# A hybrid attention and Fourier block on eight cores: a ring of five score banks, one bank of products, and one plan of side work

**Profiler page.** One profiled execution on the slowest core, in us unless ns is written; L12 is line 12 of the kernel. 1 busy time (PEld: TensorE's weight loads), 2 busy tenths in 40 slices (PEclk: granted clock), 3 DMA queues, 4 the chain that ended last, 5 costly groups with the idle time before them and its releaser, 6 DMA issues.

```text
span 981.7 us, 18190 instructions; the slowest of 8 cores (970.9 to 981.7 us)
## 1 busy us (share of the span) xinstructions
PE 885.1 (90%) x6413; PEld 449.9 (46%) x6519; DVE 332.8 (34%) x551; ACT 467.3 (48%) x639; POOL 185.6 (19%) x206
## 2 busy tenths in 40 slices
PE   1656888799999999999989999999999999999997
PEld 1323433456555555555544444444444444444443
DVE  1234675735333354445463411121111211111112
ACT  3046764778999999999843411111111111111111
POOL 3222321100000022233233311002232000000332
PEclk9967999879999999999999999999999999999999
DMA  9974914981050532222182987929433433430342
GB/s 173 163 199 140 206 38 66 157 152 59 30 92 2 133 78 72 87 87 72 59 173 77 171 145 121 176 31 144 127 109 106 67 62 60 71 44 1 86 121 94
DMA packets 55062, 99.37 MB, mean 101 GB/s; under 512 B 3376, under 2 KB 32560, under 8 KB 54848
## 3 DMA queue, kind: packets, MB, share of 16 engines
q0 software_dynamic: 37792, 46.47, 31.1%
q1 hardware_dynamic: 17184, 51.73, 17.0%
HBM read 125.58 MB, written 16.78 MB: 145 GB/s over the span
## 4 chain that ended last, share of the span: by engine, by line
PE 72%; ACT 13%; DMA 5%; issue 5%; DVE 3%; POOL 1%; ACTq 0%; DVEq 0%; POOLq 0%; another core or an unknown queue 0%; SPq 0%
PE ps L789 15%; PE ps L776 15%; PE ps L771 15%; ACT PT L902 12%; PE ps L557 9%; DMA wsh<-w_ada 5%; PE ps L452 5%; PE ps L713 4%; PE ps L668 2%; PE ps L741 1%; PE ps L756 1%; PE ps L652 1%; PE ps L515 1%; DVE p7t L1157 0%; PE ps L521 0%
## 5 line engine op out<-in xcount | busy, mean ns | idle before, releaser
L902 ACT ACTIVATE PT<-ps 128x1024 bf16<-128x1024 f32 x288 | 285.3, 1022 | 29.6 <-PE ps L557 19.0
L557 PE MATMUL ps<-QT,KT 96*128 96x512 bf16 x512 | 157.1, 389 | 14.0 <-ACT PT L902 7.4
L771 PE MATMUL ps<-h2T,wst 128*128 128x512 bf16 x689 | 164.7, 379 | 2.9 <-ACT sg L919 1.3
L776 PE MATMUL ps<-h2T,wst 128*128 128x512 bf16 x689 | 165.0, 379 | 1.0 <-DVE act L1244 0.2
L919 ACT ACTIVATE sg<-ps 128x512 f32<-128x512 f32 x88 | 52.5, 597 | 219.9 <-PE ps L771 219.9
L789 PE MATMUL ps<-wd,act 128*128 128x512 bf16 x690 | 151.5, 379 | 3.0 <-DVE act L1244 2.3
L713 PEld LDWEIGHTS ps<-Vt,PT 128*128 128x128 bf16 x2304 | 110.5, 98 | 68.9 <-issue 6.2
L1244 DVE TENSOR_TENSOR act<-sg,ps 128x512 bf16<-128x512 f32 x88 | 60.4, 687 | 216.3 <-PE ps L776 213.5
L713 PE MATMUL ps<-Vt,PT 128*128 128x65 bf16 x2304 | 119.0, 195 | 0.7 <-ACT PT L902 0.7
L789 PEld LDWEIGHTS ps<-wd,act 128*128 128x128 bf16 x704 | 68.7, 98 | 85.8 <-issue 3.2
L776 PEld LDWEIGHTS ps<-h2T,wst 128*128 128x128 bf16 x704 | 68.8, 98 | 83.5 <-issue 0.7
(11 more groups left out here) (176 smaller groups left out, 736.4 us busy)
## 6 DMA issues: line engine op xcount, KB each, us to landing
wst<-w_gate POOLq DMA_DIRECT2D x10, 1024.0 KB, 9.5
wst<-w_up POOLq DMA_DIRECT2D x10, 1024.0 KB, 14.2
xst<-x SPq DMA_DIRECT2D x16, 512.0 KB, 7.0
wring<-w_ada POOLq DMA_DIRECT2D x4, 2048.0 KB, 19.8
p7x<-x SPq DMA_DIRECT2D x16, 512.0 KB, 4.2
x1s<-p7x SPq DMA_DIRECT2D x16, 512.0 KB, 2.9
p7x<-x1s SPq DMA_DIRECT2D x16, 512.0 KB, 5.3
out<-p7x SPq DMA_DIRECT2D x15, 512.0 KB, 3.9
```

The costliest lines, as they stand in the source:

```text
L557: m = e.matmul(pb(sb + j), lhsT=k_of(h, kt), rhs=QTl[tq][0:96, h, :], start=True, stop=True)
L771: m = e.matmul(pb(6), lhsT=wst[k % 2][0][:, kc, fi * 128:(fi + 1) * 128], rhs=h2T[:, kc, tok:tok + 512], start=kc == 0, stop=kc == 7)
L776: m = e.matmul(pb(7), lhsT=wst[k % 2][1][:, kc, fi * 128:(fi + 1) * 128], rhs=h2T[:, kc, tok:tok + 512], start=kc == 0, stop=kc == 7)
L902: e.activation(out=PT[i % 3][:], in_=pb2((i % 2) * 2), func=AF.Exp).then_inc(a_exp, 1)
```

**Old kernel.**

| what | before |
|---|---|
| median (lowest, highest) of 3 runs | 982.91 us (977.55, 1087.14) |
| profiled execution: its time, span of its slowest core | 983.33 us, 981.7 us |
| PE busy, whole span | 885.1 us (90%) |
| ACT busy, whole span | 467.3 us (48%) |
| DVE busy, whole span | 332.8 us (34%) |
| share of the chain of waits: exponentials (L902), scores (L557), products (L713) | 12%, 9%, 4% |
| mean granted TensorE clock, 170 to 250 us / 250 to 520 us | 0.87 / 1.00 |

**Reference program.**

```python
h_lat = modulate(rms_norm(x, g_pre_mix[l]), sh_m, sc_m)          # x: 2048 x 1024 per core
u_f, q_a, kv_a, kr_raw = jnp.split(h_lat @ w_in[l], [512, 768, 896], axis=-1)
...                                                               # 8 heads, 96-wide queries and keys, 64-wide values
s = einsum('bqhd,bkhd->bhqk', qn_b, k_nope) + einsum('bqhr,bkr->bhqk', qr_b, k_rope)
p = jax.nn.softmax(s * scale, axis=-1)                            # 2048 queries, 256 + 2048 keys
attn_l = einsum('bhqk,bkhd->bqhd', p, v)
four_l = fourier_mix(u_f, w_fourier[l])                           # real part of a 2-D DFT, then a map per group
y_lat = concatenate([four_l, attn_l], axis=-1) @ w_out[l]
x = x + gt_m * rms_norm(y_lat, g_post_mix[l])
h2 = modulate(rms_norm(x, g_pre_ffn[l]), sh_f, sc_f)
x = x + gt_f * rms_norm(swiglu(h2, w_gate[l], w_up[l], w_down[l]), g_post_ffn[l])
# all shifts, scales and gates come from silu(c) @ w_ada[l] + b_ada[l]
```

**Modification.** The 576 score tiles go round a ring of five banks (0 to 4), in groups of 2, 2 and 1: 346 exponentials instead of 288. The scores run three groups ahead, two before. There are three probability buffers for groups of two and two for single tiles. All products use bank 5; the matmul with zeros that cleared a product bank is gone. Products of a new unit are held back until the next group's exponential is done, behind its scores. Side work is one list of jobs cut into pieces; a plan deals it out at 0.28 us for each pair of tiles, in alternating banks 6 and 7, the heads' transposes among it. One semaphore counts the jobs done by TensorE, one those that VectorE evicted. The output projection's eviction is now two of 512 columns. The w_ada ring has two buffers, loaded in another order. Waits on the front's last evictions that stood at iteration 9 stand before the first product.

```diff
+GROUPS = [(5 * q + 2 * r, 2 if r < 2 else 1) for q in range(115) for r in range(3)] + [(575, 1)]
+NG = len(GROUPS)
-Y0, YSTEP, YLEN = 139, 13, 12
-ADA_AT = {2: 10, 3: 26}
-GATE_AT = {4: 18, 5: 52}
+RATE = 0.28
+def side_jobs():
+    jobs = [(("ada", 2), 10)] + [(("ch", ci), 26 + ci) for ci in range(17)]
+    jobs += [(("gate", 4, nh), 40) for nh in range(2)] + [(("gate", 5, nh), 54) for nh in range(2)]
+    pos = [(("pos", n, part), 0) for n in range(8) for part in range(2)]
+    jobs += pos[:8] + [(("ada", 3), 85)] + pos[8:] + [(("mid",), 0)] + [(("wfo", i), 102) for i in range(8)]
+    return jobs + [(("y", t, nh), 73 + 72 * (t // 4)) for t in range(NYA) for nh in range(2)]
+def side_plan():
...
+    for m, (n0, k) in enumerate(GROUPS):
+        i = n0 // 2
+        credit = min(credit + RATE * k / 2, 0.5)
+        while credit > 0.1:
+            if cur is None:
+                if heads and i >= 18 * (heads[0] + 1) + 1:
+                    job = ("heads", heads.pop(0))
+                elif queue and i >= queue[0][1]:
+                    job = queue.pop(0)[0]
...
     def pe(e):
+        def attend(m, j):
...
+            if kt == 0 and u:
+                e.wait_ge(v_att, u)
+            for qt in range(4):
+                s = e.matmul(psum[:, 5, qt * 65:(qt + 1) * 65], lhsT=pt_of(m)[:, j * 512 + qt * 128:j * 512 + (qt + 1) * 128],
+                             rhs=Vt[:, kt, h, 0:65], start=kt == 0 and qt == 0, stop=kt == 17 and qt == 3, skip_group_check=True)
...
+        def side(j, p):
+            job, b = SIDE[j], 6 + j % 2
+            if p == 0 and j >= 2:
+                e.wait_ge(v_side, j - 1)
...
-            e.wait_ge(a_exp, i + 1)
-            if i + 2 < NIT:
-                scores(i + 2)
-            if p == 0:
-                e.matmul(pb(4 + u % 2, 260), lhsT=zeros[:, 0:128], rhs=zeros[:], start=True, stop=False)
+        for m, (n0, k) in enumerate(GROUPS):
+            fresh = [j for j in range(k) if n0 + j and (n0 + j) % 18 == 0]
+            e.wait_ge(a_exp, m + 1)
+            if fresh:
+                for j in range(fresh[0]):
+                    attend(m, j)
+            if m + 3 < NG:
+                score(m + 3)
+            if held is not None:
+                for j in range(held, GROUPS[m - 1][1]):
+                    attend(m - 1, j)
+            held = fresh[0] if fresh else None
+            if not fresh:
+                for j in range(k):
+                    attend(m, j)
+            for j, piece in SIDE_PE[m]:
+                side(j, piece)
     def act(e):
-        for i in range(NIT):
-            e.wait_ge(p_s, i + 1)
-            if i >= 3:
-                e.wait_ge(p_pv, i - 2)
-            e.activation(out=PT[i % 3][:], in_=pb2((i % 2) * 2), func=AF.Exp).then_inc(a_exp, 1)
+        for m, (n0, k) in enumerate(GROUPS):
+            e.wait_ge(p_s, m + 1)
+            old = m - 6 if m % 3 == 2 else m - 4 - (m % 3 == 0 and m < NG - 1)
+            if old >= 0:
+                e.wait_ge(p_pv, old + 1)
+            e.activation(out=pt_of(m)[:], in_=psum[:, n0 % 5:n0 % 5 + k, :].rearrange("p a b -> p (a b)"), func=AF.Exp).then_inc(a_exp, 1)
     def dve(e):
+        for m, (n0, k) in enumerate(GROUPS):
+            if (n0 + k) // 18 > n0 // 18:
+                quotient(n0 // 18)
+            for j in SIDE_END[m]:
+                evict(j)
+            y_after(m)
```

More of the change, by code:

```diff
@@ L24, with group_of @@
 NIT = 9 * len(UNITS)
-CH0, DF0, WF0 = 34, 60, 130
-Y0, YSTEP, YLEN = 139, 13, 12
+GROUPS = [(5 * q + 2 * r, 2 if r < 2 else 1) for q in range(115) for r in range(3)] + [(575, 1)]
+NG = len(GROUPS)
+def group_of(tile):
+    return next(m for m, (n, k) in enumerate(GROUPS) if n <= tile < n + k)
 NYA = 11
-Y_AT = {t: Y0 + YSTEP * t for t in range(NYA)}
 ND = 12
-ADA_AT = {2: 10, 3: 26}
-GATE_AT = {4: 18, 5: 52}
+RATE = 0.28
 BLOCKS = [(hf, fb) for hf in range(2) for fb in range(6)]
@@ new lines, in pieces @@
+def pieces(job):
+    kind = job[0]
+    if kind == "ada":
+        return [0.24] * 8
+    if kind in ("gate", "y"):
+        return [0.216] * 8
+    if kind == "pos":
+        return [0.216] * (5 if job[2] == 0 and job[1] < 4 else 4)
+    return [0.6] if kind == "mid" else [0.23]
+def side_plan():
+    queue, order, slots, ends = side_jobs(), [], {m: [] for m in range(NG)}, {m: [] for m in range(NG)}
+    heads = list(range(15))
+    credit, cur = 0.0, None
+    for m, (n0, k) in enumerate(GROUPS):
[7 more added lines that the diff above has]
+                    job = queue.pop(0)[0]
+                else:
+                    break
+                cur = [len(order), 0, pieces(job)]
+                order.append(job)
+            j, p, cost = cur
+            slots[m].append((j, p))
+            credit -= cost[p]
+            cur[1] += 1
+            if cur[1] == len(cost):
+                ends[m].append(j)
+                cur = None
+    assert not queue and not heads and cur is None, (queue, heads, cur)
+    return order, slots, ends
@@ new lines, with y_steps @@
+SIDE, SIDE_PE, SIDE_END = side_plan()
+JOB = {job: j for j, job in enumerate(SIDE)}
+Y_END = {t: next(m for m in range(NG) if JOB["y", t, 1] in SIDE_END[m]) for t in range(NYA)}
+def y_steps():
+    ends = {group_of(18 * u + 17) for u in range(32)}
+    plan, free = {}, 0
+    for t in range(NYA):
+        m = max(Y_END[t], free)
+        for step, gap in (("ysq", 0), ("ysc", 3), ("xsq", 6), ("xsc", 3)):
+            m += gap
+            while m + 1 in ends or (m + 2 in ends and step != "xsc"):
+                m += 1
+            plan.setdefault(m, []).append((step, t))
+            if step == "xsq":
+                free = m
+    return plan
@@ L219, in build @@
     ropet = [T("ropet%d" % i, [128, 2, 512], F32, R8 + i * 4 * KB) for i in range(2)]
-    tmpb = [T("tmpb%d" % i, [128, 512], F32, R3 + (30 - 2 * i) * KB) for i in range(2)]
+    tmpb = [T("tmpb%d" % i, [128, 512], F32, R3 + (30 - 4 * i) * KB) for i in range(2)]
     QTl = [T("QT%d" % g, [128, 8, 512], BF16, R2 + g * 8 * KB) for g in range(4)]
@@ L359, in build @@
     l_rope = [sem("l_rope%d" % i) for i in range(2)]
-    l_wa = [sem("l_wa%d" % i) for i in range(3)]
+    l_wa = [sem("l_wa%d" % i) for i in range(2)]
     l_gate = [sem("l_gate%d" % i) for i in range(2)]
@@ L472, in pe @@
                 e.wait_ge(l_sc, 16)
-                ada_cols(0, wsc, range(8), bank[ev])
+                ada_cols(wsc, range(8), bank[ev]).then_inc(p_ada, 1)
             elif kind == "C":
@@ L476, in pe @@
                 freed(ev)
-                ada_cols(1, wsh, range(8), bank[ev])
+                ada_cols(wsh, range(8), bank[ev]).then_inc(p_ada, 1)
                 e.wait_ge(v_shb, 1)
@@ L542, in scores @@
                 e.wait_ge(l_kr, 64)
-            if i == 1:
+            if m == 1:
                 e.wait_ge(v_qn, 8)
[L545 to L660, removed]
-                        e.wait_ge(v_wfo, 8)
-                    elif i == at:
-                        e.wait_ge(v_yc, t)
-                    if i == at and t % 4 == 0:
-                        e.wait_ge(v_cat, t + 4)
-                    for n in range((i - at) * 16 // YLEN, (i - at + 1) * 16 // YLEN):
-                        nh, ch = n // 8, n % 8
-                        m = e.matmul(pb(6 + nh), lhsT=catT[:, ch, t * 128:(t + 1) * 128], rhs=wout[:, ch, nh * 512:(nh + 1) * 512], start=ch == 0, stop=ch == 7)
-                    if i == at + YLEN - 1:
-                        m.then_inc(p_y, 1)
@@ L672, in heads_out @@
-        def heads_out(k):
-            e.wait_ge(v_att, 2 * k + 2)
-            for qt in range(4):
-                m = e.transpose(out=atT[:, qt * 128:(qt + 1) * 128], in_=att[k % 2][:, qt, :], identity=ident[:])
-            m.then_inc(p_at, 1)
-        steps = positions()
-        scores(0)
-        scores(1)
-        for i in range(NIT):
-            u, p = i // 9, i % 9
-            h, tq = UNITS[u]
-            e.wait_ge(a_exp, i + 1)
-            if i + 2 < NIT:
-                scores(i + 2)
-            if i == 0:
-                e.wait_ge(v_kvn, 5)
+            if m == 2:
+                e.wait_ge(v_kvn, 5)
@@ new lines, in score @@
+            n0, k = GROUPS[m]
+            for j in range(k):
+                n = n0 + j
+                h, tq = UNITS[n // 18]
+                if n == 12:
+                    e.wait_ge(a_bk, 20)
+                    e.wait_ge(v_bk, 20)
+                    e.wait_ge(l_kr, 80)
+                if n % 144 == 0:
+                    e.wait_ge(a_bq, 4 * (tq + 1))
+                    e.wait_ge(v_bq, 4 * (tq + 1))
+                    e.wait_ge(l_rq, 64 * (tq + 1))
+                s = e.matmul(pb(n % 5), lhsT=k_of(h, n % 18), rhs=QTl[tq][0:96, h, :], start=True, stop=True)
@@ L690, in pe @@
+            s.then_inc(p_s, 1)
+        def attend(m, j):
+            n = GROUPS[m][0] + j
+            u, kt = n // 18, n % 18
+            h, tq = UNITS[u]
+            if n == 0:
                 e.wait_ge(a_bv, 7)
@@ L703, in pe @@
```

(164 more changed lines are left out.)

232 lines of the change are left out of this document (109 added, 123 removed).

**Forecast.** It took ScalarE's exponentials to bound attention at full clock and TensorE in the slow-clock start. From 982.9 us it took 10 and 4 us off and added 9 for splits: 978 us, range 966 to 992.

**After the run.** The edit saved 1.4% of the run time.

| | before | after |
|---|---|---|
| median (lowest, highest) of 4 runs | 980.56 us (977.55, 1087.14) | 965.33 us (964.82, 967.32) |
| ratio to before, 95% interval | | 0.9855 (0.9838 to 0.9871) |
| span of the slowest core of the profiled execution | 981.7 us | 963.2 us |
| first to last exponential, median of the cores | 306.9 us | 291.5 us |
| last exponential to the first Silu of the dense layer | 13.0 us | 13.2 us |

The last three rows are medians of the cores, worked out from the starts and ends of the instructions in each core's trace; the table load that belongs to the first Silu is counted with it. The execution of 1087.14 us fell in a slower state of the chip, and the ratios and the times of the experiments leave such executions out. So 0.9855 isn't 965.33 / 980.56. Later executions of the kernel before, 18 of them, had a median of 981.7 us.

A forecast was written before the change was run, and what follows sets the result against it.

The forecast's parts named there:

- Recovery at full clock: Attention at full clock: the deeper ring and evened side work recover 10 us of idle time; all idle before exponentials 29.6 us.
- 58 more exponentials: ScalarE in attention: each split costs 172 ns, 58 cost 10.0 us, taken as 9 us for back-to-back busy time.
- The slow-clock start: Start of attention, TensorE's own work the limit: 4 us gained from later gates and the zero matmuls gone.
- The single bank of products: Unit boundaries: first products wait for reciprocal and quotient, 179 + 425 ns, behind next scores and side work; counted as nothing.
- the way to 1006 us: Unit boundaries: busy VectorE stops TensorE about 0.8 us at each of 31, nothing recovered; slower by over 2%, chance 0.11.
- The moved waits: Waits moved from iteration 9 to the first product: may cost 1 us, within the range.

**Why the prediction's direction held and its size did not.**

It forecast 978 us, 4.9 us less than the 982.9 us that it started from, in a range of 966 to 992, most likely within 2%. The kernel went from 980.56 to 965.33 us, a ratio of 0.9855: faster, within 2%, by three times as much as forecast, and the median lies 0.7 us below the range. By the ratio, 982.9 us would have become 968.7 us, inside it.

**The main cause.** The ring of five banks with scores three groups ahead brought about 9.4 us of the 15.2, as TensorE gets so far ahead that neither the round trip between the two engines nor an iteration with more side work stops ScalarE. With four banks and two groups ahead put back, everything else kept, the kernel took 980.25 us, 0.9990 of before. At full clock its pairs of key tiles 75 to 282 took 212.9 us against 203.4 in the changed kernel and 217.7 before; another 3.8 us of its loss lay behind attention, where TensorE waited for VectorE, a side effect of that edit. The other 4.9 us at full clock belong to the plan of side work and the rest of the change together. With the side work packed densely on five banks the kernel took 974.71 us, 208.5 us in those pairs, so the plan is worth 5.1 us against that packing; 1.2 us of these come from a stretch more crowded than the kernel before had. With both undone, those pairs took 217.7 us, as before, 2.1 us more in pairs 75 to 139 and 2.1 us less in pairs 139 to 282. How the 4.9 us divide stays open.

The mechanism is in the traces. Before, an exponential's end released the scores 0.25 us later, these took 0.59 us, and their exponential started 0.15 us behind them. With the exponential's own 1.02 us the trip is 2.02 us for two exponentials, which ScalarE could do in 1.84 us; at full clock no two took less than 2.016 us. Three groups ahead, ScalarE has five tiles to do in a round trip, 2.28 us at the least, and no longer waits for it, and TensorE works through iterations with more side work. How the 9.4 us divide between these two is not shown: with four banks the round trip is 1.910 us, which by itself would allow 198 us for the 207 pairs that took 212.9. On the cores with complete records TensorE's idle time before scores was 9.3 to 10.6 us and is 1.7 to 2.7 us.

**Recovery at full clock: the first step that failed.** The prediction said that ScalarE bounds attention at full clock and that 10 us of its idle time could come back. ScalarE alone was not the limit: 919 of 1648 steps of two exponentials at full clock lay at the floor of the round trip, 2.02 us, and iterations with two projection matmuls were at TensorE's pace, 1.10 us. From 330 to 480 us the exponentials filled 140.1 us by their records, with 10.6 us idle before them, but records of neighbours overlap: one of 1024 columns lasts 1.02 us and the next can start after 0.92 us. At 0.92 us these 142 exponentials need 131 of the 150 us. In all of attention 288 need 265 us, and it took 306.9 us, so there was 42 us of slack in its pace and not 29.6; 27 us of it lay in the pairs at full clock (217.7 - 207 x 0.92). There 14.3 us came back, the added exponentials already paid. In the changed kernel TensorE, not ScalarE, is the limit in the output projection (no idle time before scores from 330 to 460 us; an estimated 135 us of its own work, by start-to-start times, in the 139.3 us of pairs 139 to 282). The Trainium skill's page "ScalarE: Activation LUTs", section "What ACT_TABLE_LOAD costs", states that an ACTIVATE with immediate scale and bias takes 186 ns + 0.833 ns a column and that back-to-back ones overlap by about 93 ns. An estimate from that page of the Trainium skill is a pitch of 946 ns for 1024 columns and 520 for 512; the trace shows a similar rule with more overlap (904 to 920 ns, and 477 ns), and the measurement decides.

**58 more exponentials: the term mis-sized most.** It was charged at 9 us, from 2 x 597 - 1022 = 172 ns a split, less something for back-to-back busy time. That correction had the wrong sign as it stood: 285.3 us over 288 makes the two-bank exponential cheaper and the split dearer. By start-to-start times within the changed kernel a split costs 2 x 477 - 912 = 42 ns (912 is the mean of 904 and 920), or 58 x 0.042 = 2.4 us of ScalarE's time. Against the kernel before it cost nothing: five tiles, with one split, take 2.283 us at the least in the changed kernel, and two and a half exponentials of 0.92 us take 2.30 us. And ScalarE's time is off the path where TensorE is the limit. By the figures of that page of the Trainium skill, as an estimate, it would be 2 x 520 - 946 = 94 ns a split, between the two.

**The slow-clock start: 4 us expected, 0.8 measured.** The prediction expected 4 us there from the later gates and the dropped zero matmuls. Pairs 0 to 75 took 83.0 us before and 82.2 after, while the cores of one kernel differ by 9 us there. The median time at 1.2 GHz inside attention rose from 6.5 to 13.7 us. The changed kernel's slowest core shows it in its windows (us, then busy time of PE, PEld, DVE, ACT and POOL, PEclk, DMA, GB/s):

```profile
180.00:200.00 20.00, 16.60 (x208) 10.41 (x207) 11.99 (x21) 13.91 (x17) 1.77 (x2) 0.66 0.46 68
200.00:220.00 20.00, 18.18 (x259) 12.29 (x258) 13.71 (x28) 18.52 (x25) 0.00 (x0) 1.00 0.92 144
```

At a granted clock of 0.66 ScalarE was busy for 13.91 us of 20, at 1.00 for 18.52. The clock hides a gain. On three cores of the kernel before that spent 8.5 to 8.6 us at 1.2 GHz, pairs 0 to 75 took 83.6 to 83.9 us; on two cores of the changed kernel with 8.4 and 8.5 us they took 79.0 and 81.7. Straight lines through the eight cores of each kernel give, as an estimate, 80.1 us plus 0.49 us for each us at 1.2 GHz before, and 75.6 plus 0.51 after, so at an equal clock about 4 us came back. The given reasons are doubtful: the version with four banks put back has the later gates and no zero matmuls, and its line starts at 79.7 us; that of five banks with dense side work starts at 79.0. So the 4 us seem to need the ring and the even plan together, as far as eight points a line can tell.

**The single bank of products.** The prediction counted nothing for it and named it as the way to 1006 us. Products waited 5.5 us in all on the changed kernel's slowest core, 4.6 of them for the quotient, in place of some 0.8 us at each of 31 boundaries (25 us). The quotient was nearly always done in time behind the next scores, as had been counted. The version with four banks, dense side work and this single bank took the same 217.7 us at full clock as the kernel before, in sum of two parts that differ by 2.1 us each way.

**The moved waits.** The waits moved from iteration 9 to the first product were given 1 us at most. Nothing of them is seen: the first ten pairs took 9.2 us and before 11.5.

**What to carry to other kernels.**

Take an engine's floor from the start-to-start time of neighbours with no wait between them, never from record length or busy share: over 150 us ScalarE looked 93% busy (140.1 us), while its exponentials needed 131. Where two engines hand work back and forth, add up the round trip: from the start of an instruction to the start of the one that waits for its buffer, with the gaps at both handovers. The work that the ring holds for the engine must last longer than that. Before, it was 1.84 us against a trip of 2.02; with five banks and scores two groups ahead it was 1.4 us against 1.92, and the kernel was 3.5% slower than before; three groups ahead it is 2.28 us. The fifth bank alone did not help. Look for doubled waits in that loop: with a second wait for the same event the scores started 0.249 us after it at the least, with one 0.143, though no run changed this by itself. Check that the records are complete before reading a gap as idle time. Judge such edits on the stretch at steady clock, where here the eight cores agreed within 0.4 us, as the slow-clock start alone moved two kernels with the same program there by 3 us.

**What the runs showed of the hardware.**

Exponentials of 1024 columns from PSUM overlap by 0.10 to 0.12 us: records of 1.02 us, pitch 0.904 to 0.920 us; one of 512 columns lasts 0.60 us and has a pitch of 0.477 us. The first score matmul starts 0.143 us after the end of the exponential that it waits for at the least, and 0.249 us with two waits in a row; an exponential starts 0.15 us after its scores' records end. In the first 90 us of attention the granted clock differs between cores of one kernel, with the same work: in the kernel before, pairs 0 to 75 held from 0 to 18.9 us at 1.2 GHz, depending on the core. With five banks and scores two groups ahead, the slowest core had 0.50 from 180 to 200 us, while TensorE had been busy for 16.09 of the 20 us before it.

```profile
180.00:200.00 20.00, 18.74 (x175) 11.03 (x175) 14.97 (x28) 13.44 (x17) 0.89 (x1) 0.50 0.02 4
```

In the version with four banks and the norm's steps closer, where TensorE stood for 1.76 us late in attention, five of the eight cores then ran 3.4 us at 1.2 GHz and three did not. What makes the clock fall in the start, and whether attention could be started so that it does not, stays open.
